# Softmax sums of a dense attention: eight key tiles by 128x32 products in the column groups of TensorE

## The diff under test

- VectorE now adds 8 of a unit's 16 tiles (`DSET`) instead of 11. The other eight form two groups of four (`QUADS`). Each tile of a group is multiplied by a 128x32 matrix whose entries are 1/32, and its 32 output rows go to a quarter of bank 7 of their own (rows 0, 32, 64, 96), so that the four products of a group stand in the four column groups of the array. The two groups accumulate into the same rows.
- VectorE adds bank 7 to its own sum once; that total is cut into a high and a low part as before, and two products with the 128x128 ones go to bank 7, now from a clean start.
- Bank 6 is copied to an SBUF tile (`tmp`) as soon as P V is complete and is free after that copy; the multiplication by the reciprocal then works on SBUF.
- The last steps of a unit are split in three streams with bonuses 0.50, 0.05 (the two products) and 0.80 (reciprocal and multiplications).
- The scheduler's cost of a product with 32 output rows is set to 0.38 of that with 128. Two bonuses in mixer B are changed (0.2 to 0.4, 0.3 to 0.5).

```diff
-            return max(0.066, n / 2400.0 + 0.002)
+            return max(0.066, n * (0.38 if out.shape[0] == 32 else 1.0) / 2400.0 + 0.002)
...
+        MEMSET(ones32_t[:], 1.0 / 32, ["ones32"], eng="dve")
...
-        DSET = (0, 1, 2, 4, 5, 6, 8, 9, 10, 12, 13)
+        DSET = (0, 3, 6, 9, 10, 13, 14, 15)
+        QUADS = ((1, 2, 4, 5), (7, 8, 11, 12))
...
         def attA_sum():
+            yield from ge("Oready", 1)
...
+                        if kc == 14:
+                            yield from ge(("quad", h, qb), len(QUADS))
+                            TT(acc, acc, pb[7][:], ALU.add, ["acc", PS(7)], ["acc"])
+                            X.setf(("comb", h, qb))
+                            yield
...
-                        if kc not in DSET:
-                            MM(pb[7][:], ones_bf, pbufs[p], pe_first, False, ["ones", ("pbuf", p)], [PS(7)], inc=True)
-                            pe_first = False
+                        if last:
+                            qi = QUADS.index(last[0])
+                            if qi == 0:
+                                yield from X.alloc("La")
+                            for j, k4 in enumerate(last[0]):
+                                MM(pb[7][32 * j:32 * j + 32, :], ones32, pbufs[held[k4]], (qi == 0), (qi == len(QUADS) - 1),
+                                   ["ones32", ("pbuf", held[k4])], [PS(7)], inc=(j == 3))
+                            for k4 in last[0]:
+                                X.free("pb", held[k4])
+                            X.bump(("quad", h, qb))
...
+                    def epi(h=h, qb=qb, held=held, oa=oa):
+                        yield from X.alloc("ep")
+                        CP(tmp, pb[oa][:], [PS(oa)], ["tmp"])
+                        X.free("Oa", oa)
+                        X.later(partial(X.spawn, epi2(), 0.05, "epiL"))
+                        yield
+
+                    def epi2(h=h, qb=qb, held=held, lb=None):
+                        lb = 7
+                        yield from ge(("comb", h, qb), 1)
...
                         yield from ge(("hl", h, qb), 1)
-                        MM(pb[7][:], ones_bf, hiP, False, False, ["ones", "hiP"], [PS(7)], inc=True)
-                        yield
-                        MM(pb[7][:], ones_bf, loP, False, True, ["ones", "loP"], [PS(7)])
+                        MM(pb[lb][:], ones_bf, hiP, not fk, False, ["ones", "hiP"], [PS(lb)], inc=True)
+                        yield
+                        MM(pb[lb][:], ones_bf, loP, False, True, ["ones", "loP"], [PS(lb)])
                         X.free("acc", 0)
                         yield
-                        ACT(rec, pb[7][:], AF.Ln, [PS(7)], ["rec"])
-                        X.free("La", 7)
+                        X.later(partial(X.spawn, epi3(), 0.80, "epiR"))
+                        yield
+
+                    def epi3(h=h, qb=qb, lb=7):
+                        ACT(rec, pb[lb][:], AF.Ln, [PS(lb)], ["rec"])
+                        X.free("La", lb)
                         yield
                         ACT(rec, rec, AF.Exp, ["rec"], ["rec"], scale=-1.0)
                         yield
-                        TT(tmp, pb[6][:], rec, ALU.mult, [PS(6), "rec"], ["tmp"])
-                        X.free("Oa", 6)
+                        TT(tmp, tmp, rec, ALU.mult, ["tmp", "rec"], ["tmp"])
...
-                            fork(kq_post(b, t0, n_, n, fam == "qb"), 0.2, "kqpost")
+                            fork(kq_post(b, t0, n_, n, fam == "qb"), 0.4, "kqpost")
...
-                    fork(ex(), 0.3, "expB")
+                    fork(ex(), 0.5, "expB")
```

More of the change, by code:

```diff
@@ L396, in build_nc @@
         ones_t = sb("s_ones", [128, 128], BF16)
+        ones32_t = sb("s_ones32", [128, 32], BF16)
+        ones32 = ones32_t[:]
         pb = [es.enter_context(nc.psum_tensor("pb%d" % i, [128, 512], F32)) for i in range(8)]
@@ L924, in attA_PV @@
                 for qb in range(2):
-                    yield from X.alloc("Oa")
-                    pe_first = True
+                    oa = yield from X.alloc("Oa")
+                    held = {}
                     for kc in range(16):
@@ L930, in attA_PV @@
                         p = X.get(("P", h, qb, kc)) - 1
[L931 to L934, removed]
-                        if kc not in DSET:
-                            MM(pb[7][:], ones_bf, pbufs[p], pe_first, False, ["ones", ("pbuf", p)], [PS(7)], inc=True)
-                            pe_first = False
-                            X.free("pb", p)
-                        else:
-                            p_used((h, qb, kc), p)
+                        last = [r for r in QUADS if r[-1] == kc]
@@ new lines, in attA_PV @@
+                        MM(pb[oa][:], vtok[:, kc * 128:(kc + 1) * 128], pbufs[p], (kc == 0), (kc == 15),
+                           [("vatok", kc // 4, (kc // 2) % 2), ("pbuf", p)], [PS(oa)], inc=(kc in DSET or kc == 15))
+                        if kc in DSET:
+                            p_used((h, qb, kc), p)
+                        elif any(kc in r for r in QUADS):
+                            held[kc] = p
+                        else:
+                            yield
+                            held[kc] = p
@@ L941, in attA_PV @@
                         X.later(partial(at_add, 1.0 / 32))
                         yield
-                    def epi(h=h, qb=qb):
+                    def epi(h=h, qb=qb, held=held, oa=oa):
                         yield from X.alloc("ep")
+                        CP(tmp, pb[oa][:], [PS(oa)], ["tmp"])
[5 more added lines that the diff above has]
+                        yield from ge(("comb", h, qb), 1)
+                        fk = [held[k] for k in range(16) if k in held and not any(k in r for r in QUADS)]
+                        for i_, p in enumerate(fk):
+                            MM(pb[lb][:], ones_bf, pbufs[p], (i_ == 0), False, ["ones", ("pbuf", p)], [PS(lb)], inc=True)
+                            X.free("pb", p)
+                            yield
@@ L965, in epi @@
                         yield
-                    fork(epi(), 0.5, "epiA")
+                    fork(epi(), 0.50, "epiA")
                     yield
```

## What the kernel has to compute

```python
h = rms_norm(x, norm_gain)
qa, ka, va, ga, qb, kb, vb, gb, za, zb = split(h @ w_in)
# mixer A: 8 query heads, 2 key/value heads, head dim 128, all 2048 keys
qa, ka = axial_rotary(rms_norm(qa)), axial_rotary(rms_norm(ka))
p  = softmax(qa @ ka.T * 128 ** -0.5)          # over all keys
ya = (p @ va) * silu(ga)
# mixer B: dilated sliding windows, 12 heads in 3 groups -> yb (512 columns)
merged = sigmoid(za + b0) * (ya @ w_branch_a) + sigmoid(zb + b1) * (yb @ w_branch_b)
out = rms_norm(x + merged @ w_out)
```

## Baseline

| | us |
|---|---|
| time, median of 3 runs | 1165.56 (1165.39 to 1167.42) |
| time of the profiled execution | 1165.73 |
| span of its slowest core (core 1) | 1163.9 |
| PE busy | 1125.6 (97%) |
| DVE busy | 640.3 (55%) |
| ACT busy | 517.4 (44%) |
| PE's share of the chain that ended last | 91% |

### One profiled run, no edit

How to read it: one execution, slowest core, us unless ns; L and a number is a source line. 1 busy time by engine, 2 the same in 40 slices (tenths; PEclk the granted TensorE clock), 3 DMA queues, 4 the chain that set the end, 5 groups by cost and what they waited for, 6 DMA issues and landing times.

```text
span 1163.9 us, 17990 instructions; the slowest of 8 cores (1159.9 to 1163.9 us)
## 1 busy us (share of the span) xinstructions
PE 1125.6 (97%) x5996; PEld 558.1 (48%) x5996; DVE 640.3 (55%) x1028; ACT 517.4 (44%) x914; POOL 81.3 (7%) x166
## 2 busy tenths in 40 slices
PE   3899999999999999999999999999999999999996
PEld 2668544444444545554554454444444444444443
DVE  4779878888886665664755655521222212122155
ACT  4664788888886544544543543411111111112232
POOL 1000100000000000000000000011111101010000
PEclk9899999999999999999999999999999999999998
DMA  7982721122232324333333320255666645449533
GB/s 199 237 266 37 122 42 29 27 37 37 37 73 37 55 37 71 57 55 55 56 55 53 61 48 1 57 97 92 113 100 109 103 72 83 72 93 244 130 145 144
DMA packets 28761, 100.15 MB, mean 86 GB/s; under 512 B 3168, under 2 KB 7280, under 8 KB 25600
## 3 DMA queue, kind: packets, MB, share of 16 engines
q0 software_dynamic: 20400, 63.34, 33.0%
q1 hardware_dynamic: 8272, 35.67, 9.0%
HBM read 153.87 MB, written 8.39 MB: 139 GB/s over the span
## 4 chain that ended last, share of the span: by engine, by line
PE 91%; DMA 5%; DVE 1%; issue 1%; ACT 1%; ACTq 0%; DVEq 0%; POOLq 0%; SPq 0%
PE pb L244 91%; DMA s_wsl<-w_in 2%; DVE s_gain L244 1%; DMA s_ybT<-xt 1%; DMA s_hT<-xt 1%; DMA s_yaT<-xt 1%; DMA s_arena<-xt 1%; ACT s_arena L244 0%; DVE s_arena L244 0%; ACT s_gain L244 0%; DVE s_yaT L244 0%; ACT s_wsl L244 0%; ACT s_stat L244 0%; ACTq L1524 0%; ACT s_rs L244 0%
## 5 line engine op out<-in xcount | busy, mean ns | idle before, releaser
L244 PE MATMUL pb<-s_hT,s_wsl 128*128 128x512 bf16 (+2 forms) x3584 | 747.6, 362 | 3.2 <-DVE s_hT L244 1.9
L244 PEld LDWEIGHTS pb<-s_hT,s_wsl 128*128 128x128 bf16 x3584 | 340.4, 98 | 360.3 <-issue 6.8
L244 ACT ACTIVATE s_arena<-pb 128x512 bf16<-128x512 f32 (+3 forms) x480 | 266.7, 574 | 251.6 <-PE pb L244 193.0
L244 DVE TENSOR_TENSOR s_arena<-pb,s_arena 128x512 f32<-128x512 f32 x96 | 72.3, 753 | 262.0 <-PE pb L244 256.8
L244 ACT ACTIVATE s_arena<-pb,s_mb 128x512 f32<-128x512 f32 x64 | 43.8, 687 | 245.3 <-PE pb L244 245.3
L244 PE MATMUL pb<-s_arena 128*128 128x512 bf16 (+3 forms) x704 | 136.3, 306 | 0.1
L244 DVE TENSOR_TENSOR s_arena<-s_arena 64x512 bf16<-64x512 f32 (+2 forms) x128 | 100.7, 787 | 18.5 <-ACT s_arena L244 11.9
L244 POOL DMA_DIRECT2D s_wsl<-w_in x92 | 49.1, 534 | 824.9 <-PE pb L244 745.1
L244 DVE TENSOR_TENSOR s_arena<-s_arena,s_rope 128x512 f32<-128x512 f32 (+3 forms) x136 | 89.9, 661 | 3.9
L244 PEld LDWEIGHTS pb<-s_arena 128*128 128x128 bf16 x704 | 59.1, 98 | 52.7 <-issue 0.4
L244 DVE TENSOR_TENSOR s_gain<-s_gain 128x512 f32<-128x512 f32 (+1 forms) x104 | 71.8, 691 | 19.0 <-ACT s_gain L244 8.7
(11 more groups left out here) (78 smaller groups left out, 668.6 us busy)
## 6 DMA issues: line engine op xcount, KB each, us to landing
s_wsl<-w_in POOLq DMA_DIRECT2D x92, 512.0 KB, 5.2
y<-s_arena SPq DMA_DIRECT2D x14, 512.0 KB, 2.7
s_yaT<-xt SPq DMA_DIRECT2D x6, 1024.0 KB, 9.7
s_arena<-xt SPq DMA_DIRECT2D x4, 1024.0 KB, 17.0
s_wsl<-wba POOLq DMA_DIRECT2D x16, 256.0 KB, 4.0
s_hT<-xr SPq DMA_DIRECT2D x4, 1024.0 KB, 16.2
s_hT<-wout POOLq DMA_DIRECT2D x8, 512.0 KB, 33.9
s_ybT<-xt SPq DMA_DIRECT2D x2, 1024.0 KB, 15.1
```

The source lines that it names most:

```text
L244: ins = getattr(engine, fn[0])(**fn[1])
```

## A guess before measuring

TensorE's steps were taken to bound mixer A's stage: 1165.6 less 4.5 us for the groups and 0.5 us of idle time, about 1160.8 us with rounding for new waits; range 1154.5 to 1167.5 us.

## On the chip

Faster: a run takes 0.52% less time than it did.

The changed kernel took 1160.24 us (median of 5 runs, 1160.14 to 1161.24) against 1166.33 us for the kernel before on the same chip. The ratio is 0.9948, 95% interval 0.9937 to 0.9960: faster by 6.1 us, with an interval of 4.7 to 7.3 us. In some runs the cores of one die take longer at a lower granted clock (one of the five of the kernel before, 1391.46 us): the medians given here count such runs, while the ratios, and the gains in us that are worked out from them, leave them out, so that the two can differ a little.

A forecast was written before the change was run, and what follows sets the result against it.

The forecast's parts named there:

- the bound (TensorE's steps): Mixer A's stage: TensorE, busy 49.69 and 49.20 of 50 us, sets the pace, so time follows the sum of its steps.
- the groups: In 16 units, 32 groups at 0.40 us, 12.8 us, replace 80 full products, 17.3 us: a gain of 4.5 us.
- the idle time: Mixer A's stage: earlier release of bank 6 takes back part of 0.3 to 0.8 us in 50, counted as 0.5 us.
- the other engines are off the path: Mixer A's stage: VectorE is busy 42.35 and ScalarE 41.44 of 50 us; work leaving VectorE is worth little.
- the 80 products: Five products with the ones removed in each of 16 units, at 0.216 us a step: 17.3 us.
- a group of four 128x32 products: On TensorE: 0.22 us if wholly together, 0.38 with one emptying of the array, 0.54 with two; 0.40 taken.
- The strongest rival: The groups' four products don't overlap, each a full 0.216 us step: 10.4 us more, 1176 us; slower had chance 0.16.

## Review

### Why the prediction came out as it did

The prediction was 1160.8 us, and 1160.24 us were measured; the direction, the range and the bound (TensorE's steps) held. Two of its terms were wrong in size, in opposite directions: it gave the groups 4.5 us and the idle time 0.5 us, and on core 1 they brought 3.2 and 3.7 us. That the time came within 0.6 us is in part luck, since these two errors cancel in part; the gain that it forecast, 1165.6 to 1160.8, is 4.8 us, and 6.1 us were measured.

**What sets the pace.** The prediction said that the time follows the sum of TensorE's steps while the other engines are off the path. The first half held. On core 1 the stage that the change touches, from the last product of the input norm's sums to the first of mixer A's branch projection, went from 664.1 to 657.2 us, and steps, groups and idle steps add up to that; behind it both kernels take 400.4 us. The second half did not hold everywhere: at the end of most units TensorE stood still for VectorE.

**The main cause, first half: 80 full products against 32 groups of four.** The prediction took 17.3 us for the 80 products, which is what they are. For a group of four 128x32 products of 512 columns in four column groups it took 0.40 us, between 0.38 (one step of 0.216 us, and the array empties once for 0.16) and 0.54 (twice). It measured 0.425 us: one step of 0.216, and about 0.1 us on each side, so two changes, each smaller than the 0.16 us that the prediction took from the pipeline's 0.38. The gain is 17.3 - 32 x 0.425 = 3.7 us where 4.5 were forecast; in the changed kernel one group near the end of mixer A also waits 0.5 us for an exponential, which leaves 3.2. With the same eight products all in one column group, in the same order on TensorE, they started 0.22 us apart, a group cost 1.063 us and the kernel took 1179.91 us. The products' concurrency is the gain, not their width.

The Trainium skill, "TensorEngine Tiling (Array Packing)", Key Properties, has two rules for this: different tiles run in parallel, and changing the tiling mode drains TensorE. The traces agree with the first: the four products start within 0.01 us of each other. With the second they agree as far as they reach: before and behind a group the step is longer by some 0.1 us, in one column group as well as in four (0.31 to 0.32 us instead of 0.216). They do not tell a drain from the loading of weights, which takes 0.09 to 0.10 us and at these two places does not run ahead of its product.

The Trainium skill, "TensorE: Matmul & The Clock Gate", Measured speedup vs the span model, gives 2.38x for three such products of 512 columns. No run here has three; in this stream, with the change of mode on both sides, four of them took 0.425 us against 4 x 0.216 = 0.864 us, 2.0x.

**The main cause, second half: idle steps in mixer A.** Idle steps are what TensorE's steps are longer than the ideal one, 0.216 us for 512 columns. The prediction allowed 0.5 us for the early release of bank 6, as a part of holes that it read from TensorE's busy time (0.3 to 0.8 us in 50). By the starts of the matmuls there were 5.9 us in mixer A before and 1.6 after, so this term was 4.3 us, with 0.6 us lost again later. Two steps failed. One is the reading: a matmul counts as busy for 0.38 us and the next can start after 0.216, so holes of 0.16 us don't show, and larger ones show shortened; in the two stretches of 50 us where busy time shows 0.3 and 0.8 us of holes, the starts give 0.8 and 1.5. The other is the cause: most of the holes were not a wait for bank 6. Twelve of them, 4.4 us together, were the product of the ones with the low part of VectorE's sum, issued before VectorE had made that part (in one of them VectorE's subtraction ended at 219.42 us, and the weights of the product were loaded at 219.53). VectorE, which the prediction put off the path, was on it there.

**Who gets the idle steps out.** The parts don't add up. Each line is a kernel; the idle steps are those of mixer A on core 1, and the last column is the part of them that stands ahead of the product of the low part.

| kernel | idle steps, us | time against before | low product, us |
|---|---|---|---|
| before | 5.9 | | 4.4 |
| before, last steps as low-priority streams | 6.8 | 1.0008 | 2.4 |
| before with the groups | 4.4 | 0.9975 | 1.8 |
| changed, high and low products at bonus 0.50 | 4.0 | 0.9962 | 1.1 |
| changed | 1.6 | 0.9948 | 0.1 |
| changed without the groups | 17.4 | 1.0108 | 0.5 |
| before, 8 tiles on VectorE, 8 full products | 8.4 | 1.0135 | 0.6 |

The groups come first: with them alone the kernel is 2.9 us faster, and the low product's waits are down from 4.4 to 1.8 us. Without them the other parts bring nothing (the streams) or cost 12.6 us (copy, streams and mixer B's bonuses together). On top of the groups the copy, the separate stream of the reciprocal and mixer B's bonuses took the ratio from 0.9975 to 0.9962. In mixer A the idle steps of these two are only 0.4 us apart; as large as the whole step are the 1.6 us that the kernel with the groups alone lost, in its profiled execution, on four cores behind mixer A, where their granted clock was at half speed for 3.4 us. The low priority of the last products took the ratio from 0.9962 to 0.9948, and the low product's waits from 1.1 to 0.1 us. The intervals of neighbouring lines overlap; the idle steps of the traces give the same order. The explanation that VectorE's lighter load frees TensorE fell: with 24.6 us less of VectorE's work in 150 us and no groups the low product waited only 0.6 us, but holes at other products brought the idle steps to 8.4 us.

**The other side.** The strongest rival was that the four products don't overlap, 1176 us. It did not happen. When forced (one column group) it took 1179.91 us, more than that rival's price, because each group also pays about 0.1 us on each side, 32 x 0.2 = 6.4 us, which the fewer idle steps make good only in part.

What stays open: the changed kernel without the early copy alone was not tried, so the parts of the copy, of the reciprocal's stream and of mixer B's bonuses are known only together. Nor is it shown why the order without the groups sets exponentials behind the projections' Ln in each unit, or whether the 0.1 us on each side of a group is a drain or the loading of weights.

### What to carry to other kernels

Products that need only a few output rows are worth putting in the four column groups together: four cost about two steps here, entering and leaving included, so let them stand back to back and as many as can be had at once. A kernel that TensorE seems to fill can still have holes: take the starts of the matmuls against the ideal step, not the busy time. Where the order of the instructions is fixed at build time, the parts of a change act on the order, and what one part brings alone says little of what it brings with the others.

### What the runs showed of the hardware

- Weights of 32 columns took hardly less time to load (92 to 93 ns) than those of 128 (98 ns), but the four loads of a group start together. Timeline of PEld, core 1 after:

```profile
218.61 0.09 PEld L244 LDWEIGHTS pb<-s_gain,s_ones 128*32 128x32 bf16 x1 [0.42 <-issue]
218.61 0.09 PEld L244 LDWEIGHTS pb<-s_arena,s_ones 128*32 128x32 bf16 x1
218.62 0.10 PEld L244 LDWEIGHTS pb<-s_gain,s_ones 128*32 128x32 bf16 x2
218.94 0.33 PEld L244 LDWEIGHTS pb<-s_hT,s_wsl 128*128 128x128 bf16 x3 [0.23 <-issue]
```

- At the change between full and small products the loads don't run ahead: those of the group start with their products at 218.61, and that of the next full product with it at 218.94. In the stream of full products the load is a step ahead: the one for the product at 218.65 on core 1 before began at 218.44.
- In the kernel with the groups alone each core's TensorE waits 2.1 us at the end of mixer B. Behind that wait the granted clock stood at half speed (1.2 GHz) for some 3.4 us on four of the eight cores, and stayed at 1.00 on the other four. In the kernel before and in the changed one, whose waits there are 0.9 to 1.0 and 1.6 us, it stayed at 1.00 on all eight.
